# Half-unit loading, rounding and splitting of the first weight unit, and a reordered opening of the expert stage, in a fused fp32 network kernel

### Which function is being tuned?

```python
def swiglu(h, w_in, w_out):
    gate, up = jnp.split(h @ w_in, 2, axis=-1)
    return (jax.nn.silu(gate) * up) @ w_out
...
    h = x
    for i in range(DEPTH):
        h = h + 0.5 * swiglu(rmsnorm(h, norm_ffn1[i]), ffn1_w_in[i], ffn1_w_out[i])
...
    for gi in range(N_GROUPS_2):
        hg = jnp.einsum('td,edf->tef', xf, w_gate[gi])
        hu = jnp.einsum('td,edf->tef', xf, w_up[gi])
        act = jax.nn.silu(hg) * hu * comb[:, gi, :, None]
        out = out + jnp.einsum('tef,efd->td', act, w_down[gi])
```

### What does the change do?

At the beginning the first unit is loaded in four transfers instead of two, so that its first half (row blocks 0 and 1) has a semaphore of its own. ACT rounds its two halves behind the second of the four token parts, DVE splits them behind the second part too, and PE begins with the first half and waits for the second half two row blocks later.

In the expert stage a small SiLU ahead of need is added after the router's exponentials. The SiLU and the gate-times-up products of expert 0 go ahead of the batch-0 copies on both engines, and the first SiLU of experts 0 and 1 waits for the first token block only. The first expert that reads gathered tokens waits for them unit by unit. The small `info` matmuls (weight and destination of each gathered slot) are computed in four parts instead of one, and read in two. The `inner_hi` and `inner_lo` of block 2 go ahead of a round and a split.

```diff
+        def first_unit_act(act):
+            act.wait_ge(S("first_half_loaded"), 32)
+            nc.scalar.activation(hi[0][:, 0:UNIT // 2], raw[0][:, 0:UNIT // 2], ACT.Copy).then_inc(S("first_half_hi"), 1)
+            act.wait_ge(S("raw_loaded0"), 32)
+            nc.scalar.activation(hi[0][:, UNIT // 2:UNIT], raw[0][:, UNIT // 2:UNIT], ACT.Copy).then_inc(S("hi_ready"), 1)
+
+        def first_unit_dve(dve):
+            dve.wait_ge(S("first_half_hi"), 1)
+            nc.vector.tensor_tensor(lo[0][:, 0:UNIT // 2], raw[0][:, 0:UNIT // 2], hi[0][:, 0:UNIT // 2].bitcast(F32),
+                                    ALU.subtract).then_inc(S("first_half_lo"), 1)
+            dve.wait_ge(S("hi_ready"), 1)
+            nc.vector.tensor_tensor(lo[0][:, UNIT // 2:UNIT], raw[0][:, UNIT // 2:UNIT], hi[0][:, UNIT // 2:UNIT].bitcast(F32),
                                     ALU.subtract).then_inc(S("lo_ready"), 1)
...
         def tok_unit(pe, u, half, banks, fresh=None, it=None, per=0, between=None):
-            pe_wait_unit(pe, u, it, per)
+            if u:
+                pe_wait_unit(pe, u, it, per)
+            else:
+                pe.wait_ge(S("first_half_lo"), 1)
...
+                if u == 0 and (t, k) == (0, 2):
+                    pe_wait_unit(pe, u, it, per)
...
                     ins.then_inc(S("turned_val"), 1)
+                if n == 0 and i == 1:
+                    first_unit_act(act)
...
+                if u == 0:
+                    for k in range(2):
+                        for g in range(2):
+                            sp.dma_start(dst[:, 2 * k:2 * k + 2, g, :], in_src(i, it, half, g)[:, 2 * k:2 * k + 2, :]).then_inc(
+                                S("raw_loaded0" if k else "first_half_loaded"), 16)
+                    return
...
             nc.scalar.activation(R("se", 4), R("sx", 4), ACT.Exp).then_inc(S("rt_exp"), 1)
+            nc.scalar.activation(root[:, :], eps[:, :], ACT.Silu)
...
                 for b in blocks or BLOCKS[n]:
-                    wait_used(act, GUU[n] + 3)
+                    if n < 2 and b == BLOCKS[n][0]:
+                        act.wait_ge(S("gu_first"), n + 1)
+                    else:
+                        wait_used(act, GUU[n] + 3)
...
+            silu(0, 0)
+            silu(0, 1)
             gathered(0, 0)
             gathered(0, 2)
             gathered(0, 4)
             gathered(0, 6)
-            silu(0, 0)
-            silu(0, 1)
...
+                    if n == 2 and i == 3:
+                        inner_hi(2)
                     round_unit(act, u)
...
-                    if n == 2 and i == 3:
-                        inner_hi(2)
...
             split_unit(dve, GUU[1])
+            gate_up(0, 0)
+            gate_up(0, 1)
             gathered(0, 1)
             gathered(0, 3)
             gathered(0, 5)
             gathered(0, 7)
-            gate_up(0, 0)
-            gate_up(0, 1)
...
-                    if i == 0:
+                    if n == 1:
+                        pe.wait_ge(S("fill_hi"), i + 1)
+                        pe.wait_ge(S("fill_lo"), i + 1)
+                    elif i == 0:
                         pe.wait_ge(S("fill_hi"), 4 * m + 4)
                         pe.wait_ge(S("fill_lo"), 4 * m + 4)
...
+                    if n < 2 and i == 3 and j == 1:
+                        last.then_inc(S("gu_first"), 1)
...
-            info()
+            info(1)
             gate_up_unit(1, 3)
             for n in range(2, N_POS):
                 for i in range(4):
                     gate_up_unit(n, i)
                     if n == 2 and i < 2:
                         turn(2 + i)
+                    if n == 2 and i:
+                        info(*((2, 3, 4, 5), (6, 7, 8, 9, 10), range(11, N_POS))[i - 1])
```

More of the change, by code:

```diff
@@ L105, in build @@
             "moe_vector": (("rt_gx", 1), ("rt_sx", 1), ("chosen", 2), ("order_ready", 1), ("rank_read", 1), ("slot_ready", 2), ("xtok_lo", 4),
-                           ("info_vals", 4), ("weight_ready", 1), ("dest_ready", 1)),
+                           ("info_vals", 4), ("weight_ready", 1), ("dest_ready", 1),
+                           ("weight_rest", 1), ("dest_rest", 1)),
             "moe_scalar": (("rt_exp", 2), ("xtok_hi", 4), ("back_ready", 1), ("last_hi", 2)),
-            "moe_tensor": (("rt_mm", 1), ("rank_mm", 1), ("x_turned", 2), ("info_mm", 1), ("last_turned", 1)),
+            "moe_tensor": (("rt_mm", 1), ("rank_mm", 1), ("x_turned", 2), ("info_mm", 1), ("info_rest", 1), ("last_turned", 1)),
         }
@@ L343, in round_unit @@
         def round_unit(act, u, it=None, per=0):
-            if it is None and ("a", u) in done:
+            if it is None and (u == 0 or ("a", u) in done):
                 return
@@ L352, in split_unit @@
         def split_unit(dve, u, it=None, per=0):
-            if it is None and ("s", u) in done:
+            if it is None and (u == 0 or ("s", u) in done):
                 return
@@ L356, in split_unit @@
             nc.vector.tensor_tensor(lo[u % SPLIT][:, :], raw[raw_slot(u)][:, :], hi[u % SPLIT][:, :].bitcast(F32),
+                                    ALU.subtract).then_inc(S("lo_ready"), 1)
+        def first_unit_act(act):
[9 more added lines that the diff above has]
+            nc.vector.tensor_tensor(lo[0][:, UNIT // 2:UNIT], raw[0][:, UNIT // 2:UNIT], hi[0][:, UNIT // 2:UNIT].bitcast(F32),
                                     ALU.subtract).then_inc(S("lo_ready"), 1)
@@ L2322, in moe_pool @@
             pool.wait_ge(S("rows_zeroed"), 64)
-            pool.wait_ge(S("dest_ready"), AT["dest_ready"] + 1)
+            pool.wait_ge(S("dest_rest"), AT["dest_rest"] + 1)
             for i, b in enumerate(Y_ORDER):
@@ L2596, in gate_up @@
                     else:
-                        dve.wait_ge(S("weight_ready"), AT["weight_ready"] + 1)
+                        ready = "weight_ready" if n == 1 else "weight_rest"
+                        dve.wait_ge(S(ready), AT[ready] + 1)
                         w = weight[rows_of(b), b - 2:b - 1]
@@ L2606, in inner_lo, with block_info @@
                                         inner(e_hi, hid0_hi, b).bitcast(F32), ALU.subtract).then_inc(S("e_lo"), 1)
+            def block_info(mm, bs, weight_sem, dest_sem):
+                dve.wait_ge(S(mm), AT[mm] + 1)
+                info = ps[:, 5, 0:4 * N_ROUTED].rearrange("p (b q) -> p b q", q=4)[:, bs, :]
+                then(nc.vector.tensor_copy(winfo[:, bs], info[:, :, 3:4].rearrange("p b q -> p (b q)")))
+                nc.vector.tensor_tensor(weight[:, bs], winfo[:, bs], info[:, :, 2:3].rearrange("p b q -> p (b q)"),
+                                        ALU.add).then_inc(S(weight_sem), 1)
+                then(nc.vector.tensor_scalar(dinfo[:, bs], info[:, :, 1:2].rearrange("p b q -> p (b q)"), 1.0, moe_cols[:, 20:21],
+                                             ALU.subtract, ALU.mult))
+                nc.vector.tensor_tensor(dest[:, bs], dinfo[:, bs], info[:, :, 0:1].rearrange("p b q -> p (b q)"),
+                                        ALU.add).then_inc(S(dest_sem), 1)
             split_unit(dve, GUU[1])
+            gate_up(0, 0)
+            gate_up(0, 1)
             gathered(0, 1)
@@ L2623, in moe_dve @@
                     if n == 2 and i == 2:
[L2624 to L2632, removed]
+                        block_info("info_mm", slice(0, 2), "weight_ready", "dest_ready")
                         gate_up(1)
@@ L2641, in moe_dve @@
                                 gathered(m, f)
+                    if n == 2 and i == 3:
+                        inner_lo(2)
                     split_unit(dve, u)
@@ L2658, in moe_dve @@
                         inner_lo(1)
-                    if n == 2 and i == 3:
-                        inner_lo(2)
                     if n >= 3 and i == 3 and n - 1 in DOUBLE:
@@ L2670, in moe_dve @@
                         if n == 2 and i == 0:
+                            block_info("info_rest", slice(2, N_ROUTED), "weight_rest", "dest_rest")
                             inner_lo(3)
@@ L2744, in fill @@
                     pe.wait_ge(S("picked"), 2 * IN_BATCH[m][-1])
+                if m == 1 and f == 0:
+                    pe.wait_ge(S("fill_hi"), 4)
+                    pe.wait_ge(S("fill_lo"), 4)
                 if m == 1:
@@ L2808, in down_unit @@
                     pe.wait_ge(S("e_lo"), BLOCKS[n][-1] + 1)
+                    if n == 1:
+                        pe.wait_ge(S("dest_rest"), AT["dest_rest"] + 1)
                     if n >= 2:
@@ L2844, in first_down_unit, with info @@
                 last.then_inc(S("pair_used"), 1)
-            def info():
+            def info(*experts):
                 pe.wait_ge(S("info_vals"), AT["info_vals"] + 4)
-                pe.wait_ge(S("picked"), 2 * (N_POS - 1))
-                for n in range(1, N_POS):
+                pe.wait_ge(S("picked"), 2 * experts[-1])
+                if experts[0] > 1:
+                    pe.wait_ge(S("dest_ready"), AT["dest_ready"] + 1)
```

(10 more changed lines are left out.)

### Where does the old version spend its time?

How to read it: one execution, slowest core, us unless ns; L and a number is a source line. 1 busy time by engine, 2 the same in 40 slices (tenths; PEclk the granted TensorE clock), 3 DMA queues, 4 the chain that set the end, 5 groups by cost and what they waited for, 6 DMA issues and landing times.

```text
span 1894.8 us, 24459 instructions
## 1 busy us (share of the span) xinstructions
PE 1846.8 (97%) x9398; PEld 1525.2 (80%) x9398; DVE 1221.7 (64%) x1319; ACT 943.2 (50%) x1035; POOL 104.2 (5%) x118
## 2 busy tenths in 40 slices
PE   8999999999999999999999999989999989999997
PEld 6888998888888888888888888878888778876764
DVE  5566766566654566655555666787645767868677
ACT  5434535444544464544435443564445446767574
POOL 0100000000000000000100000103100050000000
PEclk8999999999999999999999999999999999999999
DMA  6877465777455556554746776535233357979794
GB/s 231 291 254 245 144 200 177 245 249 245 155 194 187 189 169 203 178 178 146 93 80 190 253 250 215 165 116 173 90 112 134 112 213 239 329 248 339 250 336 185
DMA packets 239273, 379.16 MB, mean 200 GB/s; under 512 B 13511, under 2 KB 149069, under 8 KB 239184
## 3 DMA queue, kind: packets, MB, share of 16 engines
q1 hardware_dynamic: 233728, 365.13, 57.3%
q0 software_dynamic: 5456, 12.81, 4.0%
HBM read 372.83 MB, written 10.30 MB: 202 GB/s over the span
## 4 chain that ended last, share of the span: by engine, by line
PE 91%; DVE 5%; ACT 2%; DMA 1%; issue 1%; SPq 0%; POOLq 0%; ACTq 0%; DVEq 0%
PE ps L373 26%; PE ps L375 26%; PE ps L374 26%; PE ps L1056 2%; PE ps L1078 1%; DVE lo L356 1%; PE ps L2756 1%; PE ps L760 1%; PE ps L1066 1%; ACT hi L350 1%; PE ps L1545 1%; PE ps L1034 1%; DVE late L1913 1%; PE ps L1560 0%; PE ps L487 0%
## 5 line engine op out<-in xcount | busy, mean ns | idle before, releaser
L356 DVE TENSOR_TENSOR lo<-raw,hi 128x2048 fp32r<-128x2048 f32 x296 | 678.1, 2296 | 326.2 <-ACT hi L350 325.0
L350 ACT ACTIVATE hi<-raw 128x2048 fp32r<-128x2048 f32 x296 | 565.2, 1915 | 364.5 <-PE ps L375 355.2
L373 PE MATMUL ps<-hi,xT_hi 128*128 128x512 f32 x1376 | 549.8, 400 | 14.4 <-DVE lo L356 7.9
L375 PE MATMUL ps<-hi,xT_lo 128*128 128x512 f32 x1376 | 538.3, 391 | 0.0
L374 PE MATMUL ps<-lo,xT_hi 128*128 128x512 f32 x1376 | 538.1, 391 | 0.0
L373 PEld LDWEIGHTS ps<-hi,xT_hi 128*128 128x128 f32 x1376 | 259.6, 189 | 69.7 <-issue 9.8
L375 PEld LDWEIGHTS ps<-hi,xT_lo 128*128 128x128 f32 x1376 | 259.4, 189 | 56.0
L374 PEld LDWEIGHTS ps<-lo,xT_hi 128*128 128x128 f32 x1376 | 260.0, 189 | 49.6
L373 PE MATMUL ps<-hi,ffn_hhi 128*128 128x512 f32 x352 | 137.8, 391 | 0.0
L375 PE MATMUL ps<-hi,ffn_hlo 128*128 128x512 f32 x352 | 137.1, 389 | 0.0
L374 PE MATMUL ps<-lo,ffn_hhi 128*128 128x512 f32 x352 | 137.0, 389 | 0.0
(11 more groups left out here) (449 smaller groups left out, 2225.5 us busy)
## 6 DMA issues: line engine op xcount, KB each, us to landing
raw<-in_ffn_w_in SPq DMA_DIRECT2D x176, 512.0 KB, 4.6
raw<-in_ffn_w_out SPq DMA_DIRECT2D x88, 512.0 KB, 4.1
raw<-in_attn_w_qkv SPq DMA_DIRECT2D x72, 512.0 KB, 4.6
raw<-in_w_in SPq DMA_DIRECT2D x64, 512.0 KB, 4.4
modraw<-in_mod_w SPq DMA_DIRECT2D x48, 512.0 KB, 6.5
raw<-in_w_gate SPq DMA_DIRECT2D x48, 512.0 KB, 4.5
raw<-in_w_up SPq DMA_DIRECT2D x48, 512.0 KB, 5.8
raw<-in_w_down SPq DMA_DIRECT2D x48, 512.0 KB, 4.4
```

The costliest lines, as they stand in the source:

```text
L350: nc.scalar.activation(hi[u % SPLIT][:, :], raw[raw_slot(u)][:, :], ACT.Copy).then_inc(S("hi_ready"), 1)
L356: nc.vector.tensor_tensor(lo[u % SPLIT][:, :], raw[raw_slot(u)][:, :], hi[u % SPLIT][:, :].bitcast(F32), ALU.subtract).then_inc(S("lo_read ...
L373: nc.tensor.matmul(dst, w_hi, x_hi, start=start, stop=False, skip_group_check=True)
L375: return nc.tensor.matmul(dst, w_lo, x_hi, start=False, stop=stop, skip_group_check=True)
```

### How fast was the old version?

| what | value |
|---|---|
| device time, median of 3 | 1903.16 us (1900.52 to 1905.74) |
| profiled execution | 1896.68 us, of which the span is 1894.8 us |
| PE busy | 1846.8 us (97%) |
| DVE busy | 1221.7 us (64%) |
| ACT busy | 943.2 us (50%) |
| POOL busy | 104.2 us (5%) |
| mean memory traffic | 202 GB/s over the span |

### Did it help?

Change in run time: -0.4%.

| what | before | after |
|---|---|---|
| device time, median of 8 runs each | 1900.03 us (1895.75 to 1905.74) | 1892.03 us (1889.85 to 1896.51) |
| span of the profiled execution | 1894.8 us | 1891.0 us |
| PE busy | 1846.8 us | 1848.8 us |

The ratio to the kernel before is 0.996, 95% interval 0.9948 to 0.9972: 8 us less by the medians, and between 5.3 and 9.9 us less by the interval.

A forecast was written before the change was run, and what follows sets the result against it. PE was taken to bound the kernel, so only its idle or slowed time at two places counted: 4.8 us at the beginning plus 5.4 us in the expert stage, 10.2 us, from 1903.2 to 1893.0 us; range 1888.5 to 1898.

The forecast's parts named there:

- The beginning, forecast at 4.8 us: First weight unit: half rounds and splits behind the second token part bring the second unit's start forward, for 4.8 us.
- start TensorE about 4 us earlier: At the beginning: PE starts near 11.8 us instead of 15.86 us, about 4 us earlier.
- the start of the second unit, forecast at 18.5 to 20 us: At the beginning: second unit, not split before about 18.5 us, starts at 18.5 to 20 us instead of about 24.
- against 0.95 and 1.15 us forecast: At the beginning: a half round should take about 0.95 us and a half split about 1.15 us.
- The expert stage, forecast at 5.4 us: Opening of the expert stage: 2.4 us at the first wait and 1.6 + 1.4 us later, 5.4 us.
- That TensorE, let go 3.0 us earlier, would run into VectorE's chain of splits and permutation steps: Expert stage: PE meets a DVE chain that moves only by 1.28 + 1.08 us, so 2.4 us is gained.
- That the low clock would vanish with the 3.0 us wait: Expert stage: the 3.0 us wait for gated products and the low clock after it vanish.
- That the later 1.6 and 1.4 us would both be kept: Expert stage: waits of 1.6 us for gated products and 1.4 us for the block-2 remainder go, and this is kept.
- The strongest way to slower: Both places: broken-up start keeps the clock low into the first units, displaced work opens new waits; 1910 us, slower 0.03.
- The table load: Expert stage: the table load, 1.28 us, leaves ACT's path ahead of the next round.

### Why was the prediction right in its time, and where a term was off?

The forecast was 1893.0 us, 10.2 us less than the 1903.16 us known then: 4.8 us at the beginning and 5.4 us in the expert stage. The changed kernel took 1892.03 us against 1900.03 us, with a ratio of 0.996 (0.9948 to 0.9972). The direction held and the time is inside the range, but the gain was 8 us and not 10.2. That the forecast time came within 1 us was in part luck: the median of the kernel before, over more runs, was itself 3.1 us lower than the one that the forecast started from, and this hid the 2.2 us by which the gain fell short.

**The main cause of the outcome.** TensorE sets the time, and it now stands idle for less time in two places. With the new beginning alone the kernel had a ratio of 0.9975 to the kernel before (4.7 us less, interval 2.5 to 7.0), with the new expert-stage opening alone 0.9982 (3.4 us, interval 0.8 to 5.9), and the product, 0.9957, agrees with the 0.996 of the whole change. At the beginning TensorE's first product started at 12.21 us instead of 15.86 us. In the expert stage waits of 3.0, 1.6, 1.4 and 0.2 us gave way to waits of 2.6 and 1.5 us, which is why that part paid less than forecast.

**The beginning, forecast at 4.8 us: right in size, one step not needed.** The step was: the rounds stand behind all four token parts, so move the first one forward, start TensorE about 4 us earlier, and let the start of the second unit, forecast at 18.5 to 20 us and not ahead of its split, set the gain. A half round took 1.06 us and a half split 1.23 us, against 0.95 and 1.15 us forecast, and TensorE started at 12.21 us, against 11.8. The second unit started at 19.63 us instead of 24.22 us, 1.2 us behind the end of its split, so the split did not bound it. The bias matmuls behind the first two units started at 25.17 us instead of 29.75 us, 4.6 us earlier, and at 24.00 us in the kernel with the beginning alone. Of the 4.6 us, 3.65 us are the earlier start, and 0.9 us are clock: the low level ended at about 16 us in the changed kernel and between 20 and 22 us in the one before.

**The expert stage, forecast at 5.4 us: mechanism right, size off; 3.4 us measured.** Three steps stood in it.

- That TensorE, let go 3.0 us earlier, would run into VectorE's chain of splits and permutation steps, and gain 2.4 us there: right. The wait at the fourth fill of the second batch of gathered tokens grew from 0.2 to 2.6 us, and the fill started 42.1 us behind the router's table load, against 44.3 and 44.6 us in two executions of the old code. In a kernel whose info matmuls (the 36 small ones that compute each gathered slot's weight and destination) were also issued earlier, moving the permutation steps behind VectorE's copies of that batch took the wait away and shortened the stage from 375.1 to 371.4 us. Moving one copy ahead of them had only moved the wait to the next odd fill, 2.0 us.
- That the low clock would vanish with the 3.0 us wait: this missed. It went from there, but the new wait at the fill was followed by its own slow stretch (a granted clock of 0.63 over 4 us, so mostly the 1.2 GHz level). Behind the fill the new code took 336.0 us to the last norm's table load, 1.5 us more than in the profile of the kernel before, which had no slow stretch there.
- That the later 1.6 and 1.4 us would both be kept: this step failed. The change spreads the 36 info matmuls over four places, and the forecast put the last of them at nothing: TensorE issues 12 of them directly ahead of the first expert's down product, VectorE sits idle 5.24 us for them before it makes the remainder that the product needs, and TensorE then waits 1.47 us. With the slow stretch behind it (0.58 over 4 us) this cost 3.0 us in the traced executions: with those matmuls one weight unit earlier the wait was gone and the stage took 375.1 us instead of 378.1 us. Of the 3.0 us forecast behind the fill, 1.6 us came against the old execution that also ran slow there (337.6 to 336.0 us).

**Why the parts can't be read from one pair of profiles.** From the router's table load to the last norm's, the stage boundaries used here as landmarks, the old expert code took 378.8 us in one profiled execution and 382.3 us in another, the new code 378.07 and 378.10 us. The old code's two lengths differ by where the clock fell. In the first it fell right behind the 3.0 us wait (0.57 over 4 us), which slowed TensorE so much that it met the VectorE chain with a wait of only 0.2 us; in the other it stayed full there, TensorE waited 1.8 us at the fill, and the clock fell behind that wait and again behind the 36 small matmuls. The 0.2 us that the forecast started from was a wait shortened by a slow clock.

Behind the same 3.0 us wait, in the same code, the clock fell to 0.57 in one execution and stayed at 1.00 in the other. The Trainium skill, page "TensorE: Matmul & The Clock Gate", section "What's actually happening", says of the gate's window that "it doesn't reset when your kernel starts", and gives this as the reason that the moment of a change of clock varies from run to run. The executions here agree with it in that the slow stretches vary; whether this is also the reason why one is missing altogether, no run here shows.

**The strongest way to slower.** It held that the earlier, broken-up start would keep the clock at the lower level well into the first units, and that displaced copies and rounds would open new waits in both places, for 1910 us. The clock stood at 0.50 from 10 to 16 us, into the first unit, and was full from about 16 us on, earlier than in the kernel before (0.50 from 12 to 20 us, 0.54 to 22 us). New waits did open in the expert stage, 2.6 and 1.5 us, but they gave back less than the change had gained.

**The table load.** The forecast moved 1.28 us of it off ScalarE's path. It was 1.28 us in both kernels, now behind the router's exponentials. The Trainium skill, page "ScalarE: Activation LUTs", section "What ACT_TABLE_LOAD costs", gives a measured load of about 1283 ns and a drain of about 1380 ns beside it. The load agrees with the rows. The drain does not show in them: before the change ScalarE's copy ends at 1526.22 us, the load starts at 1526.23 us and the SiLU at 1527.53 us, 1.30 us later, and the rows decide.

### What carries over to other kernels?

When an engine that sets the time is let go earlier, list what it meets next, to the end of the stage, and price each new wait together with the slow stretch of clock that can follow it; here waits of 2.6 and 1.5 us cost 3.7 and 3.0 us by the traced executions. A small block of instructions that was split up must be followed to its last part, since the last part decides when its readers, and everything in order behind them, can go. A wait that is short in a profile may be short only because the engine was slow just before it; compare a stage over two or more executions, from landmark to landmark, before trusting it.

### What did the runs show of the hardware that was not expected?

- Slow stretches of TensorE's clock came at the same places in some executions and not in others: the ten microseconds behind a stage boundary had 1.00 in one kernel's profile and 0.64 in the other's, in untouched code, and this alone moved a landmark from 4.6 us ahead to 0.1 us ahead.
- Short waits were followed by the low clock in some places and not in others. The 1.5 us wait ahead of the first expert's down product was, in all three executions traced with it (0.58, 0.57 and 0.57 over 4 us). The old code's waits of 1.6 and 1.4 us, in the same part of the stage, were not in either of its two (1.00 over the 4 us behind each).
- The low clock also came without a wait ahead of it: in the kernel with the beginning alone it fell to 0.61 over 4 us behind 36 matmuls of four columns each that took 3.22 us. The same 36 matmuls were followed by full clock in the profile of the kernel before. What decides between the two was not tested and stays open.
